# Hybrid pooling and gated linear attention block on eight cores: a spread of factors, a multiply and a rounding moved within the far rounds

## The diff under test

On TensorE the spread of tile `it + 2` goes ahead of the products at the end of round `it`. On VectorE the multiply of tile `it + 2` moves from the start of round `it + 1` to the end of round `it`, ahead of the forward shares there. On ScalarE the rounding of the next low rank moves from the start of the round to behind the first backward share at the end of the round before, and the rounding of the gate weights goes ahead of the sum of squares.

```diff
@@ TensorE
                 if it + 1 < FAR:
                     low_rank(it + 1)
+                if it + 2 < FAR + 1:
+                    spread_rstd(it + 2)
                 for n in m_behind(it):
                     far_product(n)
-                if it + 2 < FAR + 1:
-                    spread_rstd(it + 2)
@@ ScalarE
+            def low_rank_hi(t):
+                act.wait_ge(lr_done, t + 1)
+                if t >= 1:
+                    act.wait_ge(z_done, t)
+                act.activation(lr_split[:, :], ps[:, R_BANK, 0:P], ACT.Identity, bias=lr_shift[:, :]).then_inc(lr_hi_ready, 1)
+
             for it in range(ROUNDS):
                 before = list(m_before(it))
-                if it < FAR:
-                    act.wait_ge(lr_done, it + 1)
-                    if it >= 1:
-                        act.wait_ge(z_done, it)
-                    act.activation(lr_split[:, :], ps[:, R_BANK, 0:P], ACT.Identity, bias=lr_shift[:, :]).then_inc(lr_hi_ready, 1)
+                if it == 0:
+                    low_rank_hi(0)
...
+                if it % 2 and it // 2 + 1 < SLOTS:
+                    split_gk(it // 2 + 1)
                 if it + 4 < TILES:
                     sum_squares(it + 4)
-                if it % 2 and it // 2 + 1 < SLOTS:
-                    split_gk(it // 2 + 1)
+                if it + 1 < FAR and not m_behind(it):
+                    low_rank_hi(it + 1)
                 for i, n in enumerate(m_behind(it)):
                     bwd_share(n)
+                    if i == 0 and it + 1 < FAR:
+                        low_rank_hi(it + 1)
@@ VectorE
                 if it == FAR:
                     decay_keys(it - 1)
-                if 1 <= it and it + 1 < HALO_TILE - 1:
-                    norm_xt(it + 1)
                 if it < FAR:
                     dve.wait_ge(lr_hi_ready, it + 1)
...
                 if it % 2 and it // 2 + 1 < SLOTS:
                     split_gk(it // 2 + 1)
+                if it + 2 <= FAR:
+                    norm_xt(it + 2)
                 if it == FAR:
                     norm_xt(HALO_TILE - 1)
```

## The computation

```python
h = rms_norm(x, g_pre) * (1.0 + scale) + shift
lr_f, lr_b = h @ w_lr                              # low rank, 16 columns a direction
la = log_sigmoid(lr @ gk_up + gk_bias) / 16.0      # log decay
k  = h @ w_k
# what a far block adds to the state, before the value weights:
#   kw = k * exp(sum of the later log decays) ;  M += x_normed^T @ kw
```

## Baseline

| | before |
|---|---|
| time, median of 3 | 620.13 us (617.68 to 628.31) |
| profiled execution, its own time | 625.38 us |
| span of its slowest core (core 7) | 623.8 us |
| span of core 3 | 615.2 us |
| mean granted TensorE clock, core 7 and core 3 | 0.909 and 0.956 |
| span of the fastest core (core 4) | 614.1 us |
| TensorE busy (core 7) | 559.0 us, 90% |
| VectorE busy (core 7) | 437.6 us, 70% |
| ScalarE busy (core 7) | 327.9 us, 53% |
| GpSimd busy (core 7) | 242.3 us, 39% |

### Its profile

The page is one execution under the profiler, slowest core; times in us unless marked ns, Lnnn a source line. Parts: engine busy times, 40 slices in busy tenths (PEclk is TensorE's granted clock), DMA queues, the critical chain, the costliest instruction groups (busy, mean ns, idle before and its releaser), DMA issues.

```text
span 623.8 us, 10522 instructions; the slowest of 8 cores (614.1 to 623.8 us)
## 1 busy us (share of the span) xinstructions
PE 559.0 (90%) x3390; PEld 494.8 (79%) x3390; DVE 437.6 (70%) x581; ACT 327.9 (53%) x494; POOL 242.3 (39%) x167
## 2 busy tenths in 40 slices
PE   3689789999999999976877998998999997999993
PEld 0346668888878887755867998998999997999993
DVE  0566768788786878777899586566455689749762
ACT  2326746666666666554494741436566644433432
POOL 1005315554646556464580632286000346715000
PEclk9787978888888889989977998999999999999997
DMA  7994243424332433360423313352433565797501
GB/s 232 331 356 145 76 167 102 126 76 136 111 122 101 136 103 105 102 206 1 142 78 139 99 69 136 136 176 95 136 136 136 203 205 185 217 299 250 197 1 69
DMA packets 19686, 91.04 MB, mean 146 GB/s; under 512 B 3232, under 2 KB 3232, under 8 KB 12848
## 3 DMA queue, kind: packets, MB, share of 16 engines
q1 hardware_dynamic: 18768, 85.12, 40.8%
q0 software_dynamic: 576, 4.19, 2.1%
q10 hardware_dynamic: 288, 1.05, 0.6%
HBM read 89.30 MB, written 1.05 MB: 145 GB/s over the span
## 4 chain that ended last, share of the span: by engine, by line
PE 72%; DVE 11%; issue 5%; ACT 5%; DMA 5%; SPq 1%; DVEq 0%; ACTq 0%
PE ps L729 12%; PE ps L730 11%; PE ps L731 11%; PE ps L614 4%; PE ps L615 4%; PE ps L616 4%; PE ps L668 4%; DMA ada_w<-ada 4%; PE ps L669 4%; PE ps L670 4%; DVE w_lo L1353 3%; PE ps L604 2%; PE ps L583 1%; DVE m_sum L1498 1%; PE ps L829 1%
## 5 line engine op out<-in xcount | busy, mean ns | idle before, releaser
L1353 DVE TENSOR_TENSOR w_lo<-stage,w_hi 128x1024 fp32r<-128x1024 f32 x82 | 127.4, 1581 | 49.4 <-ACT w_hi L996 49.3
L996 ACT ACTIVATE w_hi<-stage 128x1024 fp32r<-128x1024 f32 x82 | 85.3, 1057 | 100.4 <-PE ps L731 90.7
L729 PE MATMUL ps<-h_own_hi,w_hi 128*128 128x256 f32 (+1 forms) x384 | 111.6, 291 | 8.0 <-DVE w_lo L1353 5.2
L1717 POOL TENSOR_TENSOR m_sum<-m_sum,m_part 128x512 f32<-128x512 f32 x63 | 84.2, 1345 | 75.0 <-ACT m_part L1005 74.6
L730 PE MATMUL ps<-h_own_lo,w_hi 128*128 128x256 f32 (+1 forms) x384 | 110.6, 288 | 0.0
L731 PE MATMUL ps<-h_own_hi,w_lo 128*128 128x256 f32 (+1 forms) x384 | 110.2, 287 | 0.0
L729 PEld LDWEIGHTS ps<-h_own_hi,w_hi 128*128 128x128 f32 x384 | 74.6, 194 | 9.0 <-issue 8.9
L731 PEld LDWEIGHTS ps<-h_own_hi,w_lo 128*128 128x128 f32 x384 | 74.6, 194 | 0.0
L730 PEld LDWEIGHTS ps<-h_own_lo,w_hi 128*128 128x128 f32 x384 | 74.2, 193 | 0.1
L1005 ACT ACTIVATE m_part<-ps,scale_bwd 128x512 f32<-128x512 f32 x56 | 38.1, 685 | 39.0 <-DVE m_sum L1366 35.5
L668 PE MATMUL ps<-kw_hi,xn_hi 128*128 128x512 f32 x112 | 48.9, 436 | 5.8 <-ACT m_part L1005 4.9
(11 more groups left out here) (261 smaller groups left out, 1444.3 us busy)
## 6 DMA issues: line engine op xcount, KB each, us to landing
stage<-chunks SPq DMA_DIRECT2D x41, 1024.0 KB, 5.5
xs<-xr SPq DMA_DIRECT2D x17, 512.0 KB, 5.9
ada_w<-ada SPq DMA_DIRECT2D x8, 1024.0 KB, 15.2
xt<-xt SPq DMA_DIRECT2D x16, 512.0 KB, 7.0
xr_s<-xr SPq DMA_DIRECT2D x13, 512.0 KB, 3.3
gate_w<-ada POOLq DMA_DIRECT2D x4, 1024.0 KB, 7.6
gk_in<-gk SPq DMA_DIRECT2D x9, 256.0 KB, 6.7
wk_in<-wk SPq DMA_DIRECT2D x4, 512.0 KB, 20.8
```

The costliest lines, as they stand in the source:

```text
L729: pe.matmul(bank, lhs[0], rhs[0], start=first, stop=False)
L996: act.activation(w_hi[n % 2][:, :, cols], stage[n % STAGES][:, :, cols], ACT.Copy).then_inc(chunk_hi, 1)
L1353: dve.tensor_tensor(w_lo[n % 2][:, :, cols], stage[n % STAGES][:, :, cols], w_hi[n % 2][:, :, cols].bitcast(F32), ALU.subtract).then_inc(c ...
L1717: pool.tensor_tensor(m_sum[1][:, c, :], m_sum[1][:, c, :], m_part[n % 2][:, :], ALU.add).then_inc(m_bwd_added, 1)
```

## Expected

The far rounds were taken to run at TensorE's rate. Odd turns (1.82 us before, 1.9 after) and other turns gave nothing, the last far round about 1.2 us less: forecast 1 us less, 619 us, range 613 to 626 us.

## Timing with the edit

The kernel now needs 1.3% more time.

The changed kernel takes 627.21 us (626.67 to 627.57, 4 runs) against 619.67 us before (617.68 to 628.31, 4 runs): a ratio of 1.0132, 95% interval 1.0105 to 1.0159. The medians differ by 7.5 us, so the kernel became slower, by less than 2%; 619 us were forecast, in a range of 613 to 626 us. One of the four executions before, 628.31 us, was a slow one, and the ratio leaves it out.

What follows compares the result with a forecast made beforehand.

Steps and rivals of the forecast that it cites:

- The chain: Odd-to-even turn: the 1.21 us multiply delays the first forward share, the first backward share and so the fourth product, about 1.2 us.
- the sum of the odd turn: TensorE's waits at the odd-to-even turn: 1.82 us before (0.68 bank, 1.14 low rank) against 1.9 us after, so nothing gained.
- two products hide the multiply: At the other turns TensorE makes two products instead of three and waits for neither bank nor low rank; no cost.
- The last far round: There VectorE has more to do than TensorE and loses one multiply to the round before: about 1.2 us less.
- The strongest way to the other side: Later share costs 1.2 us at all six turns, removed wait returns as another: 7 us more, 627 us; no separate chance.
- The slower core as a shield: Far rounds: lower-clock cores lose almost nothing to waits; core 7, which set the time, had only 0.6 us to give.
- The opposite rival: Earlier-rounded gate weights let VectorE hide the multiply; six waits of 6.6 us go on full-clock cores, about 613 us; no separate chance.

## Afterwards

### Why the prediction was wrong

**What cost the time.** The multiply of x^T ahead of VectorE's forward shares is the cause. With it alone put back to the start of the next round, the kernel took 0.9954 of the time before the change, against 1.0132 and 1.0142 with it in place, and TensorE's wait for a bank at the odd turns fell from about 2.6 us to 0.85 us. On a core that was otherwise at full clock (core 0) the change cost 6.8 us in ten rounds: TensorE stood idle for 4.8 us more and was busy for 2.0 us more, with three falls of its clock.

**The chain was seen rightly.** At the turn from an odd to an even round TensorE makes five products in three banks, and the fourth waits until ScalarE has taken its share of the first, which waits for VectorE's share. The prediction said that VectorE goes from the gate weights straight into the shares, so the multiply of 1.21 us would delay the first forward share, ScalarE's backward share behind it, and the fourth product. The changed kernel's timeline shows it link by link.

**The step that failed is the sum of the odd turn.** The prediction set two waits of TensorE before the change, for the bank and for the low rank, 1.82 us together, against one of 1.9 us for the bank after it, and called the change "nothing" there. Both sides were mis-sized.

- The gain was read from one turn, 1.14 us, the largest of the five in these rounds. The five of that core waited 3.6 us in all for the low rank, 0.7 us each. The total of 6.6 us in six waits, given beside it, reached back to the first rounds and held one wait of 3.0 us.
- The cost was put at 0.68 + 1.2 = 1.9 us for the bank; the waits were mostly 2.3 to 2.8 us. The 1.9 us are right for the multiply of that turn: with it early in odd rounds alone the wait was about 1.9 us. The missing 0.7 us comes from the even rounds. The prediction said that there two products hide the multiply. At that turn they do, as almost nothing waits. But the next odd turn pays: with the multiply early in even rounds alone, its wait rose from 0.85 to 1.5 us.
- How the next odd turn pays was not foreseen. VectorE did not come late to the odd round. Its subtraction there (the rest of h, two tensors in SBUF) now ran beside GpSimd's sum for 1.8 us instead of 0.5 us and took 1.94 us instead of 1.36 us, which put the gate weights 0.5 us later. ScalarE's part belongs to it: with the multiply early in all rounds and ScalarE's part put back, the subtraction took 1.24 us in the odd rounds and the wait was 1.8 us. The last 0.1 to 0.2 us stay open.

So the turn before the change cost 0.7 + 0.7 us of waits, and after it 2.6 us.

**A term that was left out: the clock.** Behind 14 of 32 waits of 1.8 us or more the granted clock fell to 1.2 GHz and the two products behind the wait took 4.3 us instead of 2.8 us. In the four kernels whose waits there are at most 1.7 us (before, multiply put back, ScalarE's part alone, multiply early in even rounds) none of 148 turns lost it. Not all of the 1.5 us is lost for good, as the bank's wait at the next odd turn was 2.25 to 2.52 us behind a fall and 2.61 to 2.67 us otherwise (the six cores not at the lower clock for most of the stretch, second to fifth turn). The stretch took 157.9 us on the core with one fall, 158.7 and 158.9 us on two with two, and 158.9 to 159.6 us on three with three. By these cores a fall costs about 0.6 us, and the falls about 1.4 of the 6.1 us that the stretch grew in the mean; this is an estimate. The Trainium skill, "TensorE: Matmul & The Clock Gate", section "A second HAM failure mode: psum-queue depth-cycling", describes a kernel in which small idle gaps at PSUM banks between groups of matmuls make the clock swing between its two levels; this trace agrees that the clock swings behind waits at PSUM banks, but here a single wait of 2.3 to 2.8 us stood ahead of each fall, and behind 18 of the 32 waits the clock did not fall.

**The last far round** was to give 1.2 us, since VectorE had one multiply less to do there. It did not: core 0 took 38.8 us from its 14th logits to its first products of own weights before and 39.7 us after, and TensorE's wait for VectorE ahead of the last decay sums rose from 2.0 to 2.4 us.

**The strongest way to the other side** was named at 6 x 1.2 = 7 us more, 627 us, and the kernel took 627.2 us. That the size agrees is luck in part, as its sum is a different one: it had the removed wait come back as another one, while the removed wait stayed away (none for the low rank in that stretch) and the longer subtraction and the clock filled its place.

**The slower core as a shield.** A core at the lower clock for the whole far part should lose little, as the prediction said. It did: the stretch took 160.0 and 160.2 us on two such cores before, and 161.6 and 162.4 us on two after. But the other cores, with spans of 614 to 616 us before and 619 to 624 us after, came up level with the slow ones (622 and 624 us before, 622 and 626 us after) and no longer left room below them.

**The opposite rival**, that gate weights rounded earlier by ScalarE would let VectorE finish early enough to hide the multiply (about 613 us), did not come: VectorE began its operation on the gate weights 10.2 us behind the odd round's logits before and 10.5 us after, mean of the turns at full clock.

### What to carry to other kernels

When an operation moves forward on an in-order engine, list what it now stands ahead of, and follow each of these to the buffer that it frees; the price is paid there. Look also at what then runs beside what, as part of the price can come a round later: here a VectorE operation grew by 0.6 us once GpSimd's sum fell on it. Take the size of a wait that a change removes from the mean of all its occurrences in the stretch, not from the one turn that was looked at. And move one engine at a time: here ScalarE's part alone gave a ratio of 0.9963, and with VectorE's part that became a loss.

### What the runs showed of the hardware

TensorE's granted clock fell from 2.4 to 1.2 GHz behind single waits of 1.81 to 2.78 us in an otherwise busy stretch, behind 50 of the 124 waits of 1.8 us or more in the four kernels that have them. In the changed kernel the two products behind such a wait took 4.3 us instead of 2.8 us.

VectorE's rest of h, a subtraction of two SBUF tensors, took longer where GpSimd's sum ran at the same time. Core 0, groups by line, 100 to 250 us, before:

```profile
L1263 DVE TENSOR_TENSOR h<-xt,h 128x1024 fp32r<-128x1024 f32 x9 | 10.9, 1216 | 0.0
L1717 POOL TENSOR_TENSOR m_sum<-m_sum,m_part 128x512 f32<-128x512 f32 x44 | 56.2, 1293 | 40.4 <-ACT m_part L1005 40.4
```

And after:

```profile
L1270 DVE TENSOR_TENSOR h<-xt,h 128x1024 fp32r<-128x1024 f32 x10 | 17.4, 1741 | 2.6 <-ACT h L924 2.5
L1724 POOL TENSOR_TENSOR m_sum<-m_sum,m_part 128x512 f32<-128x512 f32 x43 | 62.5, 1468 | 38.0 <-ACT m_part L1005 37.3 <-POOL m_sum L1724 0.5
```

From 1.22 to 1.74 us, with GpSimd's sum from 1.29 to 1.47 us. With ScalarE's part put back it is 1.23 us again, with ScalarE's part alone 1.59 us: with the earlier shares of ScalarE, GpSimd's sum runs beside it. In the odd rounds, mean of the cores at full clock, the subtraction took 1.22 us before (0.1 us of it beside the sum), 1.36 us with the multiply put back (0.5 us beside it) and 1.94 us with the multiply early in even rounds (1.8 us beside it). The Trainium skill, "SBUF — State Buffer", section "Who interferes with whom", says that a VectorE instruction with two SBUF inputs contends with a GpSimd instruction that reads SBUF. This trace agrees: the multiply of the same 128 x 1024, with one input in PSUM, ran beside GpSimd's sum for 1.1 to 1.2 us before the change and not at all after it, and took 1.21 to 1.22 us in both kernels.
